# Cross attention's output projection in two halves of heads, the first among the cache loads of heads 2 and 3

### What is the reference?

```python
def cross_attn(h, mk, mv, w):
    B, T, _ = h.shape
    q = (h @ w['w_cq']).reshape(B, T, X_HEADS, X_HD)          # 4 heads of 512
    s = jnp.einsum('bthd,bnhd->bhtn', q, mk.astype(q.dtype)).astype(jnp.float32) * (X_HD ** -0.5)
    p = jax.nn.softmax(s, axis=-1)
    o = jnp.einsum('bhtn,bnhd->bthd', p.astype(h.dtype), mv.astype(h.dtype)).reshape(B, T, D_MODEL)
    return o @ w['w_co']                                       # 2048 x 2048

def block(x, rg_h, rg_conv, C, n, m, ml_conv, mk, mv, w):
    y, new = mixer(rmsnorm(x, w['g_mix']), rg_h, rg_conv, C, n, m, ml_conv, w)
    x = x + y.astype(x.dtype)
    x = x + cross_attn(rmsnorm(x, w['g_xattn']), mk, mv, w).astype(x.dtype)
    hf = rmsnorm(x, w['g_ffn'])
    x = x + (jnp.square(jax.nn.relu(hf @ w['w_up'])) @ w['w_down']).astype(x.dtype)
    return x, new
```

### What does the change do?

The weights `w_co` are packed in blocks of 8 input chunks (two heads) by 512 output columns instead of 16 chunks by 256. The first four blocks (heads 0 and 1) are loaded and used among the key blocks of heads 2 and 3, and each of their 48 partial sums is added to `X`; the last four (heads 2 and 3) follow the caches. The cache blocks are put in a new order with them. The prompt softmax of a head is done in one call, with four P buffers instead of two. ScalarE's copy of the turned sample outputs is a step of its own, later in its list.

```diff
@@ -352,7 +352,7 @@
         off_s = p.at
         p = Plan(nc, off_t, off_s)
         E = [p.put("E", [2, 256], F32) for _ in range(2)]
-        P = [p.put("P", [2, 256], BF16) for _ in range(2)]
+        P = [p.put("P", [2, 256], BF16) for _ in range(4)]
         p = Plan(nc, off_small, off_bk)
         nsum = p.put("nsum", [NT], F32)
         ZP = [p.put("ZP", [2, NS, NS], BF16) for _ in range(2)]
@@ -412,26 +412,34 @@
         for j in range(8):
             plan_h(("out", j), w_out_d[j])
         NF = len(HL)
+        def plan_co(*blocks):
+            for j in blocks:
+                plan_h(("co", j), w_co_d[j])
         plan_cq(0, 1, 2)
         plan_k(0, 0, 1)
         plan_cq(3)
         plan_k(0, 2, 3)
         plan_cq(4)
         plan_k(1, 0, 1)
+        plan_v(0, 0)
         plan_cq(5)
         plan_k(1, 2, 3)
-        plan_v(0, 0, 1)
         plan_cq(6)
-        plan_v(0, 2, 3)
-        plan_k(2, 0, 1)
+        plan_v(0, 1, 2, 3)
         plan_cq(7)
-        plan_k(2, 2, 3)
         plan_v(1, 0, 1, 2, 3)
-        plan_k(3, 0, 1, 2, 3)
+        plan_k(2, 0)
+        plan_co(0)
+        plan_k(2, 1, 2)
+        plan_co(1)
+        plan_k(2, 3)
+        plan_co(2)
+        plan_k(3, 0, 1, 2)
+        plan_co(3)
+        plan_k(3, 3)
         plan_v(2, 0, 1, 2, 3)
         plan_v(3, 0, 1, 2, 3)
-        for j in range(8):
-            plan_h(("co", j), w_co_d[j])
+        plan_co(4, 5, 6, 7)
         for g in range(4):
             for j in range(8):
                 plan_h(("up", g, j), w_up_d[g * 8 + j])
@@ -948,7 +956,7 @@
                         for i in range(2):
                             for nh in range(2):
                                 c0 = nh * 512 + (pr * 2 + i) * 128
-                                t = e.transpose(psb(b)[:, c0:c0 + 128], P[pr][:, i, nh * 128:(nh + 1) * 128], idb[:, :])
+                                t = e.transpose(psb(b)[:, c0:c0 + 128], P[hf * 2 + pr][:, i, nh * 128:(nh + 1) * 128], idb[:, :])
                         t.then_inc(PE.sem, PE.up("tp", h, hf, pr))
 
             def prompt_values(h):
@@ -967,8 +975,8 @@
                     kp = slot[:, :, :].rearrange("p (t c) n -> p t c n", t=4)
                     if tq == 0:
                         e.wait_ge(DVE.sem, DVE.at("cq", h * 4 + 3, 2))
-                        if h > 1:
-                            e.wait_ge(ACT.sem, ACT.at("Es", h - 2))
+                        if h > 0:
+                            e.wait_ge(ACT.sem, ACT.at("Es", h - 1))
                     for t4 in range(4):
                         for dc in range(4):
                             t = e.matmul(PS[0:16, 6, (h % 2) * 256:(h % 2) * 256 + 256], Zq[h % 2][:, dc, tq * 4 + t4, :], kp[:, t4, dc, :], start=tq == 0 and t4 == 0 and dc == 0, stop=tq == 3 and t4 == 3 and dc == 3)
@@ -1003,6 +1011,25 @@
                     t = e.transpose(psb(b)[:, dc * 16:(dc + 1) * 16], osb[:, dc * 128:(dc + 1) * 128], idb[0:16, 0:16])
                 t.then_inc(PE.sem, PE.up("ot", h))
 
+            def co_block(jb):
+                part, cb = divmod(jb, 4)
+                slot, hi = h_in(("co", jb))
+                w = slot[:, :, :].rearrange("p (c a) n -> p c (a n)", a=2)
+                if cb == 0:
+                    for h in (2 * part, 2 * part + 1):
+                        for hf in range(2):
+                            e.wait_ge(DVE.sem, DVE.at("pv", h, hf, 2))
+                            e.wait_ge(ACT.sem, ACT.at("pv", h, hf, 3))
+                        e.wait_ge(ACT.sem, ACT.at("ot", h))
+                for j in range(4):
+                    m = cb * 4 + j
+                    for ti, (t0, n) in enumerate(TM):
+                        b = take(("co", part, m, ti), DVE, "co", part, m, ti)
+                        for c in range(8):
+                            t = e.matmul(PS[:, b, 0:n], w[:, c, j * 128:(j + 1) * 128], qc[:, part * 8 + c, t0:t0 + n], start=c == 0, stop=c == 7)
+                        t.then_inc(PE.sem, PE.up("co", part, m, ti))
+                PE.note("h", hi)
+
             cq_block(0)
             cq_block(1)
             cq_block(2)
@@ -1016,49 +1043,42 @@
             prompt_values(0)
             prompt_scores(1)
             sample_scores(1, 0, 1)
+            sample_values(0, 0)
             cq_block(5)
             prompt_transposes(1)
             sample_scores(1, 2, 3)
-            sample_values(0, 0, 1)
             cq_block(6)
             sample_probs(1)
             prompt_values(1)
             prompt_scores(2)
-            sample_values(0, 2, 3)
-            sample_scores(2, 0, 1)
+            sample_values(0, 1, 2, 3)
             cq_block(7)
             sample_out(0)
             prompt_transposes(2)
-            sample_scores(2, 2, 3)
             sample_values(1, 0, 1, 2, 3)
-            sample_probs(2)
             prompt_values(2)
             prompt_scores(3)
-            sample_scores(3, 0, 1, 2, 3)
             sample_out(1)
+            sample_scores(2, 0)
+            co_block(0)
+            prompt_transposes(3)
+            sample_scores(2, 1, 2)
+            co_block(1)
+            prompt_values(3)
+            sample_scores(2, 3)
+            co_block(2)
+            sample_probs(2)
+            sample_scores(3, 0, 1, 2)
+            co_block(3)
+            sample_scores(3, 3)
             sample_values(2, 0, 1, 2, 3)
-            prompt_transposes(3)
             sample_probs(3)
-            prompt_values(3)
+            sample_values(3, 0)
             sample_out(2)
-            sample_values(3, 0, 1, 2, 3)
+            sample_values(3, 1, 2, 3)
             sample_out(3)
-            for jb in range(8):
-                slot, hi = h_in(("co", jb))
-                for j in range(2):
-                    m = jb * 2 + j
-                    for ti, (t0, n) in enumerate(TM):
-                        b = take(("co", m, ti), DVE, "co", m, ti)
-                        if m == 0:
-                            for hf in range(2):
-                                e.wait_ge(DVE.sem, DVE.at("pv", 3, hf, 2))
-                                e.wait_ge(ACT.sem, ACT.at("pv", 3, hf, 3))
-                            if ti == 2:
-                                e.wait_ge(ACT.sem, ACT.at("ot", 3))
-                        for c in range(16):
-                            t = e.matmul(PS[:, b, 0:n], slot[:, c, j * 128:(j + 1) * 128], qc[:, c, t0:t0 + n], start=c == 0, stop=c == 15)
-                        t.then_inc(PE.sem, PE.up("co", m, ti))
-                PE.note("h", hi)
+            for jb in range(4, 8):
+                co_block(jb)
 
             for g in range(4):
                 for jb in range(8):
@@ -1566,6 +1586,8 @@
                 if h > 0:
                     e.wait_ge(PE.sem, PE.at("ot", h - 1))
                 e.activation(osb[:, :], PS[0:16, 7, :], AF.Copy).then_inc(ACT.sem, ACT.up("osb", h))
+
+            def sample_turned(h):
                 e.wait_ge(PE.sem, PE.at("ot", h))
                 e.activation(qc[:, h * 4:h * 4 + 4, 1024:NT], psb(pacc.bank(("ot", h)))[:, 0:64].rearrange("p (c t) -> p c t", c=4), AF.Copy).then_inc(ACT.sem, ACT.up("ot", h))
             prompt_exps(0)
@@ -1578,16 +1600,20 @@
             prompt_out(1)
             prompt_exps(2)
             sample_sums(0)
+            sample_turned(0)
             prompt_turned(2)
-            sample_exps(2)
+            sample_sums(1)
             prompt_out(2)
             prompt_exps(3)
-            sample_sums(1)
-            sample_exps(3)
+            sample_turned(1)
             prompt_turned(3)
             prompt_out(3)
+            sample_exps(2)
+            sample_exps(3)
             sample_sums(2)
+            sample_turned(2)
             sample_sums(3)
+            sample_turned(3)
             for m in range(16):
                 norm_input("ffn", P_GFFN, m)
             norm_root("ffn")
@@ -2182,12 +2208,10 @@
             def prompt_norm(h, pr):
                 e.wait_ge(ACT.sem, ACT.at("Ep", h, pr))
                 e.reciprocal(smp[:, pr % 2, 6:8], smp[:, pr % 2, 2:4]).then_inc(DVE.sem, DVE.up())
-                if pr > 1:
-                    e.wait_ge(PE.sem, PE.at("tp", h, 0, pr % 2))
-                elif h > 0:
-                    e.wait_ge(PE.sem, PE.at("tp", h - 1, 1, pr))
+                if h > 0:
+                    e.wait_ge(PE.sem, PE.at("tp", h - 1, pr // 2, pr % 2))
                 e.wait_ge(DVE.sem, DVE.n)
-                e.tensor_tensor(P[pr % 2][:, :, :], E[pr % 2][:, :, :], smp[:, pr % 2, 6:8].unsqueeze(2).to_broadcast([128, 2, 256]), ALU.mult).then_inc(DVE.sem, DVE.up("P", h, pr))
+                e.tensor_tensor(P[pr][:, :, :], E[pr % 2][:, :, :], smp[:, pr % 2, 6:8].unsqueeze(2).to_broadcast([128, 2, 256]), ALU.mult).then_inc(DVE.sem, DVE.up("P", h, pr))
 
             def prompt_softmax(h):
                 prompt_max(h, 0)
@@ -2197,8 +2221,6 @@
                 e.wait_ge(DVE.sem, DVE.n)
                 prompt_max(h, 2)
                 prompt_max(h, 3)
-
```

(37 more changed lines are left out.)

### What did one profiled run look like?

The page is one execution under the profiler, slowest core; times in us unless marked ns, Lnnn a source line. Parts: engine busy times, 40 slices in busy tenths (PEclk is TensorE's granted clock), DMA queues, the critical chain, the costliest instruction groups (busy, mean ns, idle before and its releaser), DMA issues.

```text
span 2275.7 us, 37374 instructions; the slowest of 8 cores (2256.6 to 2275.7 us)
## 1 busy us (share of the span) xinstructions
PE 2061.7 (91%) x14378; PEld 1370.5 (60%) x14378; DVE 926.5 (41%) x1618; ACT 656.5 (29%) x1198; POOL 112.5 (5%) x206
## 2 busy tenths in 40 slices
PE   3978688999999979998857999999999999999997
PEld 1446466676676746665523666666666666666664
DVE  4565444536455447632211333333333333333255
ACT  3455444566565423211111332100210021002221
POOL 1000000000000000000000000000000000000000
PEclk9989799999999989999978999999999999999998
DMA  9646698765533699368899346666666666666512
GB/s 226 112 103 144 149 196 136 128 110 90 92 71 66 122 223 193 62 118 142 150 168 163 75 87 135 135 130 141 124 138 126 138 127 141 124 144 126 106 61 101
DMA packets 73118, 291.40 MB, mean 128 GB/s; under 512 B 13406, under 2 KB 26846, under 8 KB 50418
## 3 DMA queue, kind: packets, MB, share of 16 engines
q0 software_dynamic: 34592, 191.56, 49.1%
q1 hardware_dynamic: 38354, 97.45, 15.3%
HBM read 448.57 MB, written 32.23 MB: 211 GB/s over the span
## 4 chain that ended last, share of the span: by engine, by line
PE 77%; DMA 10%; DVE 4%; ACT 4%; issue 3%; another core or an unknown queue 1%; SPq 0%; DVEq 0%; ACTq 0%; POOLq 0%
PE ps L1073 20%; PE ps L1092 15%; PE ps L486 11%; PE ps L924 5%; PE ps L1059 5%; PE ps L1113 5%; PE ps L905 5%; DMA stg<-xT 3%; PE ps L494 3%; DMA hs<-cv 2%; DMA hs<-w_cq 1%; DMA hs<-ck 1%; PE ps L974 1%; PE ps L512 1%; DMA hs<-w_co 1%
## 5 line engine op out<-in xcount | busy, mean ns | idle before, releaser
L1073 PE MATMUL ps<-hq,hs 128*128 128x347 bf16 (+1 forms) x3072 | 453.9, 311 | 0.0
L1073 PEld LDWEIGHTS ps<-hq,hs 128*128 128x128 bf16 x3072 | 300.4, 98 | 152.7
L486 PE MATMUL ps<-xn,hs 128*128 128x347 bf16 (+1 forms) x2208 | 351.8, 319 | 25.7 <-ACT xrb L1184 16.0
L1092 PE MATMUL ps<-hG,hs 128*128 128x347 bf16 (+1 forms) x2304 | 340.3, 311 | 0.0
L486 PEld LDWEIGHTS ps<-xn,hs 128*128 128x128 bf16 x2208 | 218.6, 100 | 142.4 <-issue 30.1
L1600 ACT ACTIVATE hG<-tmp 128x347 bf16<-128x347 f32 (+1 forms) x192 | 94.5, 493 | 693.8 <-DVE tmp L2276 693.7
L1092 PEld LDWEIGHTS ps<-hG,hs 128*128 128x128 bf16 x2304 | 225.3, 98 | 114.5
L2276 DVE SCALAR_TENSOR_TENSOR tmp<-ps,nsum 128x347 f32<-128x347 f32 (+1 forms) x192 | 99.4, 519 | 310.9 <-PE ps L1073 304.5
L2290 DVE TENSOR_TENSOR X<-X,ps 128x347 f32<-128x347 f32 x144 | 74.3, 516 | 227.9 <-PE ps L1092 227.9
L494 PE MATMUL ps<-hs,xn 128*128 128x256 bf16 x1024 | 120.3, 278 | 12.0 <-ACT mtail L1206 8.0
L924 PE MATMUL ps<-hq,hs 128*128 128x347 bf16 (+1 forms) x768 | 118.3, 317 | 13.8 <-DMA hs<-w_cq 10.9
(11 more groups left out here) (378 smaller groups left out, 2135.2 us busy)
## 6 DMA issues: line engine op xcount, KB each, us to landing
hs<-w_in POOLq DMA_DIRECT2D x32, 1024.0 KB, 10.7
hs<-w_up POOLq DMA_DIRECT2D x32, 1024.0 KB, 10.2
hs<-w_down POOLq DMA_DIRECT2D x28, 1024.0 KB, 10.4
stg<-xT SPq DMA_DIRECT2D x32, 520.0 KB, 5.4
hs<-ck POOLq DMA_DIRECT2D x16, 1024.0 KB, 10.5
hs<-cv POOLq DMA_DIRECT2D x16, 1024.0 KB, 19.6
Ut<-s_C SPq DMA_DIRECT2D x32, 512.0 KB, 6.1
o_sC<-Ut SPq DMA_DIRECT2D x32, 512.0 KB, 8.2
```

Source lines behind the costliest of these rows:

```text
L486: t = e.matmul(PS[:, b, 0:n], slot[:, c, j * 128:(j + 1) * 128], xn_[:, c, t0:t0 + n], start=c == 0, stop=c == 15)
L1073: t = e.matmul(PS[:, b, 0:n], slot[:, c, j * 128:(j + 1) * 128], hq[:, c, t0:t0 + n], start=c == 0, stop=c == 15)
L1092: t = e.matmul(PS[:, b, 0:n], slot[:, c, j * 128:(j + 1) * 128], hG[:, c, t0:t0 + n], start=c == 0, stop=c == 15)
```

### How long did it take before?

| what | value |
|---|---|
| time, median of 3 runs | 2276.52 us (2274.85 to 2278.53) |
| profiled execution | 2277.19 us, span 2275.7 us on the slowest core (2256.6 to 2275.7) |
| TensorE matmul busy | 2061.7 us, 91% |
| VectorE busy | 926.5 us, 41% |
| ScalarE busy | 656.5 us, 29% |
| bytes moved | 291.40 MB, mean 128 GB/s |
| output projection (L1059) | 115.4 us busy in 768 matmuls, 314 ns each |
| first block of output weights | waited for 2.6 us |
| cache blocks, issue to landing | 10.5 us (keys), 19.6 us (values), medians |

### Faster or slower?

Faster: a run takes 1.2% less time than it did.

The changed kernel takes 2249.34 us, median of 4 runs (2247.04 to 2252.61), against 2275.68 us; the ratio is 0.988 with a 95% interval of 0.9866 to 0.9893. It is faster by 26.3 us.

What follows compares the result with a forecast made beforehand. It took loads of 1 MB blocks to bind while the caches stream in. Moving 57.7 us of matmuls among them, with four blocks loaded earlier, saves 31.8 us, less 4 for holes, net 28: 2248.5 us, range 2238 to 2262.

Steps and rivals of the forecast that it cites:

- worst case: Cross attention: the ring stands still while each first-half block is used, nothing is hidden; 2282 us, chance 0.03 for slower.
- the 5 us: Part of the slower case: waits for the softmax and the turned outputs ahead of the first-half blocks add some 5 us.
- The bound: From 1064 to 1232 us loads of 1 MB blocks bind, not matmuls: DMA share 0.96, TensorE busy 112.66 of 168 us.
- The price of a load: Four output blocks ahead of the last cache blocks, 6.48 us each, move the projection's closing stretch from 1231.7 to 1257.7 us.
- The holes: A block of 14.4 us holds one of four slots, so the block waiting for it is issued late; 4 us taken off.
- the softmax in one go: With the four P buffers, it only shortens short waits that the loads cover.
- 57.7 us of matmuls moved: Half of the output projection's 115.43 us of matmuls moves in among the loads; 57.7 us remain behind them.
- 28 forecast: Net saving in us: 31.8 us from the projection ending at 1315.4 instead of 1347.2 us, less 4 us.
- VectorE held: In the second half an output row takes VectorE 2.8 us against 3.6 us of matmuls, so it just keeps up.

### Why the forecast of 2248.5 us held, and where two of its steps missed

**The cause.** In cross attention, while the caches of keys and values are read, the kernel goes at the pace of its loads, which come in blocks of 1 MB through a ring of four slots, and half of the output projection was moved into TensorE's idle time there. The kernel went from 2275.68 to 2249.34 us. With the output blocks all behind the caches, and the rest of the change kept, the ratio to the kernel before was 0.996 (0.993 to 0.999); with the interleaving it is 0.988 (0.9866 to 0.9893). In the mean of the cores the stage from the query blocks to the end of the projection went from 389.4 us to 380.8 us without the interleaving and to 361.6 us with it: of 27.8 us, 19.2 are the interleaving's and 8.6 the rest of the change's. The forecast's worst case, a ring that stands still while each moved block is used, did not come: during the second and the fourth block the DMA share, the share of time in which the load queue's engines are busy, was 0.99 and 1.01. Of the 5 us that it gave to waits for the softmax and the turned outputs, 3.2 us came, ahead of the first block.

**The bound was read rightly.** The forecast said that the stretch is bound by loads, from a DMA share of 0.96 beside 112.66 us of matmuls in 168. With 50 us of the moved matmuls (seven eighths) left out and their loads kept, the closing half started only 12.5 us earlier. If TensorE had set the pace it would have been 50. By the measured 6.25 us for a block, 2.10 MB in float32 at its source and 1.05 MB in bf16 in its slot, this kernel reads at an estimated 336 GB/s. The Trainium skill, "DMA: Bandwidth & Descriptors", section "Bandwidth", puts what each of the two cores of an HBM domain gets when both stream at about 358 GB/s. The measured rate is 6% below that; no run here shows that it is this limit that binds.

**The price of a load was right.** Forecast: four more blocks ahead of the last cache block, 6.48 us each, 26 us, from 24 blocks counted in the kernel before. (22 of the 24 are cache blocks: 22 follow the seventh query block, 18 the eighth and last.) Measured by adding the four loads with only an eighth of their matmuls: 25.0 us, 6.25 us each.

**The holes were mis-sized.** Holes are times in which the queue has nothing to load, since all four slots are taken. Forecast: 4 us, after one hole seen behind a query block. Measured: leaving out seven eighths of the matmuls of the four blocks gave back 12.5 us in the mean, 16.9 us on the profiled core, and raised the DMA share from 0.90 to 0.99. One hole had been counted where three of the four blocks make one: summed by windows, during and behind the first block 8 us are missing, behind the second 2, during and behind the third 5, and none during the fourth. A block of 14.3 us or more in one of four slots lets only three loads go on, and the first block came when two of the three had been issued 13 and 21 us earlier, so the share fell to 0.63 while it ran; the second came behind three loads issued within 5 us of it and had 0.99. Spreading the blocks with three cache blocks between each two took the share to 0.94 and the closing half 6.0 us forward in the mean of the cores, so how large the holes are depends on how the blocks stand, not on the block alone.

**A gain was missing from the sum.** The forecast put the softmax in one go at nothing, as hidden behind the loads, and the new order of the cache blocks did not enter its sum. With the interleaving undone and the rest kept the projection still started 9.0 us earlier than before, and the kernel was faster (0.996, 0.993 to 0.999). The seventh of the eight query blocks, which had come 11.1 us after its issue with TensorE waiting 5.1 us for it, now has 9 and not 10 cache blocks ahead of it; in the changed kernel its load was issued 88.7 us behind the start of the query matmuls, before 108.1 us. With the interleaving undone the queue moved 156 instead of 134 GB/s from 990 to 1061 us (DMA share 0.90, not 0.75), where TensorE sets the pace and slots had stood still. What is loaded ahead there is missing from the loads that bind later: one and a half blocks at 6.25 us are 9.3 us, which fits the 9.0. The stretch was in the trace before the forecast, with its share of 0.75; the new order of loads in it was not worked through. How the 9.0 us divide stays open: with the softmax in one go alone the projection started 3.1 us earlier in one profile, but its ratio of 0.9991 (0.997 to 1.0012) shows no gain, and the new order and the new packing were not tried apart.

**So the total is closer than its parts.** In the mean of the cores: 57.7 us of matmuls moved, less 25.0 for four loads, less 12.5 for holes, less 1.1 because the closing half took 58.8 us and not 57.7, is 19.1 us; with 8.6 us from the rest 27.7 us, against 28 forecast and 26.3 measured by the times. The 25.0 and the 12.5 are two parts of one measured delay of 37.5 us, so they must add up to it; what is measured is where it divides. The holes cost 8.5 us more than forecast and the rest of the change gave 8.6 us that the forecast had at nothing. That these two cancel is luck: the total held, two of its terms did not.

**VectorE held**, as forecast: in the closing half, the last 384 matmuls of the output projection, an output row takes 3.54 us, three additions of 0.52 us and one of 1.24 us fit, and the matmuls run on without a wait.

### What carries over to other kernels?

Where loads set the pace, moving matmuls in among them is worth their time less that of the loads that go ahead of the last one, and less the holes: count for each long block what the other slots still have to load while it is used. Three short blocks between each two long ones, as many as there are other slots, served better here than two, one and three, but still left 8.2 us of holes. Look also at the stretch ahead of the bound one: where the queue stands still for want of a free slot (a share of 0.75 here), an order that frees slots sooner may be worth time. A total that comes out right does not show that its terms were; leave the new work out of the changed kernel to price them.

### What did the runs show of the hardware?

A block of the same 96 matmuls took 14.32 us on some cores and up to 17.22 us on others, in the same kernel and behind the same wait of 3.15 us. So it is with the first output block of the changed kernel, on core 0 and on core 3, the slowest: time, then busy times and granted clock at its start.

```profile
1112.51 14.32 PE L1029 MATMUL ps<-qc,hs 128*128 128x347 bf16 x96 [3.15 <-DVE smp L2210]
1112.50:1115.50 3.00, 2.99 (x21) 2.00 (x22) 1.57 (x3) 0.00 (x0) 0.00 (x0) 1.00 1.04 175
...
1132.91 17.16 PE L1029 MATMUL ps<-qc,hs 128*128 128x347 bf16 x96 [3.16 <-ACT qc L1592]
1133.00:1136.00 3.00, 3.00 (x11) 1.51 (x11) 1.12 (x2) 0.00 (x0) 0.00 (x0) 0.50 1.06 194
1136.00:1139.00 3.00, 3.00 (x12) 1.59 (x11) 0.53 (x2) 0.00 (x0) 0.00 (x0) 0.54 1.03 153
```

On core 3 the granted clock was at 0.50, the lower of its two levels (1.2 of 2.4 GHz), for the first 3 us and 0.54 in the next 3; on core 0 it stayed at 1.00. Five more cores took 14.32 us, one 15.60 us. In two profiles of the kernel four of the sixteen cores had 17.1 us or more there. Three of them had late starts of the closing half, 307.8, 310.6 and 305.9 us behind the start of the query matmuls, the fourth 302.7 us; of the other twelve all had 300.8 to 303.5 us but one, which had 307.7. So in this block some 3 us depend on whether the clock falls in a short wait; which core it hit was not the same in the two profiles, and that it sets the slowest core's time is not shown. Ahead of the fourth output block TensorE waited longer, 3.3 to 5.0 us, and fifteen of the sixteen took 15.7 to 16.9 us for its 96 matmuls, one 14.32 us.
